# x tiles first, weight casts by 1 MB pieces, the mixed unit's result stored once (two-layer hybrid decoder, 8 cores)

**Profile.** The page is one execution under the profiler, slowest core; times in us unless marked ns, Lnnn a source line. Parts: engine busy times, 40 slices in busy tenths (PEclk is TensorE's granted clock), DMA queues, the critical chain, the costliest instruction groups (busy, mean ns, idle before and its releaser), DMA issues.

```text
span 2217.6 us, 51822 instructions; the slowest of 8 cores (2191.0 to 2217.6 us)
## 1 busy us (share of the span) xinstructions
PE 1816.4 (82%) x19452; PEld 955.8 (43%) x19452; DVE 1103.8 (50%) x1940; ACT 1020.2 (46%) x1788; POOL 532.0 (24%) x828
## 2 busy tenths in 40 slices
PE   3788897796878899778967997789679769799887
PEld 1344443353333454334533552345435646345433
DVE  2344554453255554635646546455544536564453
ACT  3453565231376533615565335254633545633451
POOL 2331322100122210302144014242330321320230
PEclk9999999898999999989989998999889989999999
DMA  9999849969855766893565345955554954373354
GB/s 216 225 198 215 182 119 194 165 161 204 234 132 208 163 135 189 178 241 106 168 166 131 101 158 134 242 140 144 184 169 138 328 210 167 106 239 125 96 176 161
DMA packets 101395, 385.31 MB, mean 174 GB/s; under 512 B 10848, under 2 KB 11488, under 8 KB 96480
## 3 DMA queue, kind: packets, MB, share of 16 engines
q1 hardware_dynamic: 70256, 260.75, 37.1%
q0 software_dynamic: 30896, 121.25, 28.1%
HBM read 397.29 MB, written 97.52 MB: 223 GB/s over the span
## 4 chain that ended last, share of the span: by engine, by line
PE 46%; DMA 18%; ACT 12%; issue 11%; DVE 8%; POOL 4%; another core or an unknown queue 1%; SPq 1%; DVEq 0%; ACTq 0%; POOLq 0%
PE dense L766 22%; PE dense L761 10%; PE solve L789 7%; PE comm L789 3%; DMA sb_xr<-x 3%; DMA wsc_three<-sb_wbuf 2%; ACT L221 2%; PE dense L763 2%; DMA wsc_four<-sb_wbuf 1%; DMA wsc_out<-w_out_p 1%; DMA sb_wbuf<-w_in_p 1%; DMA sb_xt<-x 1%; DMA sb_wbuf<-wsc_three 1%; DMA sb_xt<-x_scratch_a 1%; ACT sb_xn L1009 1%
## 5 line engine op out<-in xcount | busy, mean ns | idle before, releaser
L766 PE MATMUL dense<-sb_hT,sb_wbuf 128*128 128x512 bf16 (+3 forms) x4608 | 1011.3, 370 | 106.6 <-DVE sb_rk L1280 30.1
L766 PEld LDWEIGHTS dense<-sb_hT,sb_wbuf 128*128 128x128 bf16 x4608 | 432.5, 101 | 544.5 <-issue 194.7
L761 PE MATMUL dense<-sb_wbuf,sb_yT 128*128 128x512 bf16 x1408 | 339.2, 391 | 27.7 <-DMA sb_wbuf<-wsc_out 9.9
L761 PEld LDWEIGHTS dense<-sb_wbuf,sb_yT 128*128 128x128 bf16 x1408 | 130.7, 100 | 183.3 <-issue 49.1
L789 PE MATMUL solve<-sb_PR 64*64 64x64 bf16 (+1 forms) x5632 | 149.0, 202 | 57.6 <-issue 18.9
L221 ACT ACT_TABLE_LOAD x144 | 184.8, 1283 | 3.6 <-PEq L444 1.1
L789 PEld LDWEIGHTS solve<-sb_PR 64*64 64x64 bf16 x5632 | 128.8, 110 | 124.4 <-issue 123.8
L1327 DVE TENSOR_TENSOR sb_PR<-solve,sb_cb 128x512 bf16<-128x512 f32 x256 | 164.1, 682 | 36.3 <-PE solve L789 36.0
L1080 ACT ACTIVATE dense<-dense 128x512 f32<-128x512 f32 x88 | 51.2, 582 | 256.9 <-DVE sb_hT L1286 256.9
L1676 POOL TENSOR_TENSOR sb_Hf<-sb_hs,sb_sC 128x256 f32<-128x256 f32 x64 | 44.8, 700 | 477.8 <-DVE sb_hs L1360 477.6
L1128 ACT CAST sb_PR<-solve 128x512 bf16<-128x512 f32 x160 | 93.9, 587 | 123.9 <-PE solve L789 111.5
(11 more groups left out here) (191 smaller groups left out, 2535.0 us busy)
## 6 DMA issues: line engine op xcount, KB each, us to landing
sb_wbuf<-wsc_four SPq DMA_DIRECT2D x132, 512.0 KB, 6.0
sb_wbuf<-wsc_three SPq DMA_DIRECT2D x93, 512.0 KB, 4.8
sb_wbuf<-wsc_out SPq DMA_DIRECT2D x80, 512.0 KB, 5.0
sb_wbuf<-w_in_p POOLq DMA_DIRECT2D x47, 512.0 KB, 12.3
wsc_four<-sb_wbuf SPq DMA_DIRECT2D x32, 512.0 KB, 13.6
wsc_out<-w_out_p POOLq DMA_DIRECT2D x8, 2048.0 KB, 26.8
wsc_four<-w_in_p POOLq DMA_DIRECT2D x8, 2048.0 KB, 23.4
sb_xt<-x SPq DMA_DIRECT2D x9, 1024.0 KB, 9.4
```

Source lines behind the costliest of these rows:

```text
L761: mm = e.matmul(P[:, :], lhsT=yT[:, k, c * 128:(c + 1) * 128], rhs=wide(k), start=s_, stop=t_)
L766: mm = e.matmul(P[:, 0:m], lhsT=wt[:, k, :], rhs=hh[:, k, tn - m:tn], start=s_, stop=t_)
```

**Starting point.**

- median of 3 runs: 2227.16 us (2217.75, 2227.16, 2356.44)
- the profiled execution, its own time: 2219.15 us
- span of its slowest core (core 7): 2217.6 us
- spans of the 8 cores: 2191.0 to 2217.6 us
- TensorE matmul busy: 1816.4 us (82%)
- VectorE, ScalarE, GpSimd busy: 1103.8, 1020.2, 532.0 us
- HBM read, written (core 7): 397.29 MB, 97.52 MB
- chain that ended last, by engine: PE 46%, DMA 18%, ACT 12%, issue 11%, DVE 8%, POOL 4%

**Computes.**

```python
D_MODEL, BATCH, SEQ, DEPTH = 2048, 4, 2048, 2

def hybrid_layer(x, pre_w, post_w, w_in, ..., w_out):
    h = rms_norm(x, pre_w)
    proj = h @ w_in                                   # 2048 -> 6016 columns
    za, zb, zc, zd, gate = jnp.split(proj, SPLITS, axis=-1)
    ya = rwkv7_mixer(token_shift(za, mu), ...)        # delta-rule state, carried along the sequence
    yb = swa_sink_attention(zb, sinks)                # window 128
    yc = pool_mixer(zc, pool_w, pool_scale)           # causal windows 2/4/8/16
    yd = spatial_gating(zd, sgu_norm_w, sgu_w, sgu_b) # chunks of 128 tokens
    y = jnp.concatenate([ya, yb, yc, yd], axis=-1) * jax.nn.silu(gate)
    return x + rms_norm(y @ w_out, post_w)

def reference(x, ...):
    h = x
    for l in range(DEPTH):
        h = hybrid_layer(h, ...)                      # parameters of layer l
    return h
```

**Change tried.** At the start, the three small parameter loads and the first three weight pieces are no longer issued ahead of the x tiles: the first weight piece is issued after the sum of squares of tile 0, the next ones after tiles 1, 2 and 3, and the small parameters last. For unit 0 the sum of squares of tile i+1 now stands ahead of the scaling of tile i. The 21 casts become 79 casts of one piece each (1 MB read, 0.5 MB written), spread evenly over the chunks of twelve stretches; each group of columns has its own scratch tensor, and a load waits for its group's last piece. `x_scratch_b` is now the first 1536 rows of the output tensor, so unit 5's result is stored once; the host picks the rows from there.

```diff
@@ -34,7 +34,7 @@
 LAST_LIGHT = 6
 MIX = 5
 JOIN = 7
-OUT_ROW = {5: 0, 7: 512, 8: 768}
+OUT_ROW = {7: 1536, 8: 1792}
 
 X1_AT = {0: ("a", 0), 1: ("b", 0), 3: ("b", 512), 5: ("b", 1024)}
 NW = 3
@@ -162,9 +162,9 @@
     t = np.zeros((128, NI), np.uint32)
     l = 0 if half else 1
     for names in (G3, G4, OUTS):
-        for n, g in enumerate(names):
+        for g in names:
             for j in range(parts(g)):
-                t[:, IX["w", g, j]] = ((l * len(names) + n) * parts(g) + j) * 128 + p
+                t[:, IX["w", g, j]] = (l * parts(g) + j) * 128 + p
     for u, first in XROWS.items():
         for i in range(ntile(u)):
             t[:, IX["x", u, i]] = first[half] + i * 128 + p
@@ -340,13 +340,21 @@
             n0, ns = base[LAST_LIGHT] - 2, 6
         if u == JOIN + 1:
             n0, ns = b0 - 22, 5
-        for i in range(ntile(u)):
-            if u and i == 0:
-                put(n0 - 4, "nx", u)
-            put(n0 + ns * i if u else -1, "na", u, i)
-            put(n0 + ns * i + 2 if u else -1, "nb", u, i)
-            for h in range(2):
-                put(n0 + ns * i + 4 + h if u else -1, "nt", u, i, h)
+        for i in range(ntile(u) + 1):
+            if u == 0:
+                if i < ntile(u):
+                    put(-1, "na", u, i)
+                if i:
+                    put(-1, "nb", u, i - 1)
+                    for h in range(2):
+                        put(-1, "nt", u, i - 1, h)
+            elif i < ntile(u):
+                if i == 0:
+                    put(n0 - 4, "nx", u)
+                put(n0 + ns * i, "na", u, i)
+                put(n0 + ns * i + 2, "nb", u, i)
+                for h in range(2):
+                    put(n0 + ns * i + 4 + h, "nt", u, i, h)
         if u == MIX:
             put(base[LAST_LIGHT - 2] + 4, "mr")
             put(b0, "mz")
@@ -461,11 +469,9 @@
     cb_d = din("cbf", [128, NCB], BF16)
     eye_d = din("eye_pairs", [128, 64], BF16)
     cf_d = din("cf32", [128, 132])
-    out_d = nc.dram_tensor("out", [1280, D], F32, kind="ExternalOutput").ap()
-    wsc3 = nc.dram_tensor("wsc_three", [L * 5 * 3 * 128, 2048], BF16).ap()
-    wsc4 = nc.dram_tensor("wsc_four", [L * 8 * 4 * 128, 2048], BF16).ap()
-    wsco = nc.dram_tensor("wsc_out", [L * 4 * 4 * 128, 2048], BF16).ap()
-    x1_d = {"a": nc.dram_tensor("x1_scratch_a", [1024, D], F32).ap(), "b": nc.dram_tensor("x1_scratch_b", [1536, D], F32).ap()}
+    out_d = nc.dram_tensor("out", [2304, D], F32, kind="ExternalOutput").ap()
+    wsc = {g: nc.dram_tensor("wsc_" + g, [L * parts(g) * 128, 2048], BF16).ap() for g in G3 + G4 + OUTS}
+    x1_d = {"a": nc.dram_tensor("x1_scratch_a", [1024, D], F32).ap(), "b": out_d[0:1536, :]}
 
     def sb(stk, name, shape, dt=F32):
         return stk.enter_context(nc.sbuf_tensor("sb_" + name, list(shape), dt))
@@ -584,7 +590,7 @@
     casts += [(1, g) for g in ("X", "A0", "A1", "A2", "A3", "C", "GA", "GB", "GC", "Q", "GD", "VD", "U", "O0", "O1", "O2", "O3")]
 
     STORED = [g for g, _ in GIN if g not in ()]
-    LATER = [(0, "O%d" % m) for m in range(4)] + [(0, g) for g in ()] + [(1, g) for g in ('X', 'A0', 'A1', 'A2', 'A3', 'C', 'GA', 'GB', 'GC', 'Q', 'GD', 'VD', 'U', 'O0', 'O1', 'O2', 'O3')]
+    LATER = [(0, "O%d" % m) for m in range(4)] + [(1, g) for g in ('X', 'A0', 'A1', 'A2', 'A3', 'C', 'GA', 'GB', 'GC', 'Q', 'GD', 'VD', 'U', 'O0', 'O1', 'O2', 'O3')]
     d_cast = {lg: sig("dma_cast%d%s" % lg, 16) for lg in casts}
 
     EMPTIED = {"nt": [v_nrm], "pp": [a_pre, v_pre], "rw": [v_rw], "ru": [a_rw], "rh": [v_rw, a_rw], "gn": [v_gn, a_gn],
@@ -610,21 +616,14 @@
         k = GOFF[g][0] // 128 + j
         return win_d[l, k:k + n]
 
-    def scratch(g):
-
-        if g[0] == "O":
-            return wsco, 4, int(g[1])
-        return (wsc3, 5, G3.index(g)) if g in G3 else (wsc4, 8, G4.index(g))
-
-    def w_bf16(l, g, j=0, n=1):
-        t, names, k = scratch(g)
-        r0 = ((l * names + k) * parts(g) + j) * 128
-        return t[r0:r0 + n * 128, :]
+    def w_bf16(l, g, j):
+        r0 = (l * parts(g) + j) * 128
+        return wsc[g][r0:r0 + 128, :]
 
     def written(q, l, g, j):
 
         if (l, g) in LATER:
-            q.wait_ge(d_cast[l, g], "done")
+            q.wait_ge(d_cast[l, g], parts(g) - 1)
         else:
             q.wait_ge(d_ws[PI[0, g, j] % NP], (0, g, j))
 
@@ -1495,17 +1494,19 @@
               "sv": dve_sv, "sw": dve_sw, "sg": dve_sg, "fo": dve_fo}
 
 
-    def cast(q, n):
-        k = parts(n[1])
-        q.e.dma_start(out=w_bf16(*n, 0, k).rearrange("(c p) n -> p c n", c=k), in_=w_f32(*n, 0, k).rearrange("c p n -> p c n")).then_inc(*d_cast[n].hit("done"))
-
-
-    CAST_IN = [(1, "A0"), (1, "A2"), (0, "O0"), (0, "O1"), (1, "GA"), (1, "GB"), (1, "GC"), (1, "C"), (1, "VD"), (3, "X")]
-    CAST_IN += [(3, "A2"), (1, "O1"), (3, "GA"), (3, "Q"), (3, "VD"), (4, "X"), (4, "A3"), (5, "GA"), (5, "GC"), (5, "C")]
-    CAST_IN += [(5, "VD")]
-    assert len(CAST_IN) == len(LATER)
+    def cast(q, l, g, j):
+        q.e.dma_start(out=w_bf16(l, g, j), in_=w_f32(l, g, j)[0]).then_inc(*d_cast[l, g].hit(j))
+
+
+    QUEUE = [(l, g, j) for l, g in LATER for j in range(parts(g))]
+    SPANS = [((0, 'GD', 0), (0, 'U', 3), 1), ((1, 'X', 0), (1, 'A3', 2), 10), ((0, 'O0', 0), (0, 'O3', 3), 8), ((1, 'GA', 0), (1, 'U', 3), 15), ((2, 'X', 0), (2, 'A3', 2), 2), ((3, 'X', 0), (3, 'A3', 2), 8), ((1, 'O0', 0), (1, 'O3', 3), 5), ((3, 'GA', 0), (3, 'U', 3), 5), ((4, 'X', 0), (4, 'A3', 2), 6), ((5, 'X', 0), (5, 'A3', 2), 9), ((3, 'O0', 0), (3, 'O3', 3), 5), ((6, 'X', 0), (6, 'C', 3), 5)]
+    CAST_AT = {}
+    for first, last, n in SPANS:
+        ks = [k for k in range(CKI[first], CKI[last] + 1)]
+        for i in range(n):
+            CAST_AT.setdefault(ks[i * len(ks) // n], []).append(QUEUE.pop(0))
+    assert not QUEUE
     X_COPY = ("A0", "A2", "GB", "Q")
-    CAST_AT = {CKI[ug + (min(c for u, g, c in CKI if (u, g) == ug),)]: lg for ug, lg in zip(CAST_IN, LATER)}
 
     def first_load(q, k):
 
@@ -1524,11 +1525,6 @@
 
     def pool_prog(q):
         e = q.e
-        for n, (o_, i_) in enumerate(((wua, wua_d), (poolw, poolw_d), (wsT, wsT_d))):
-            flat = o_[:].rearrange("p l n -> p (l n)") if n == 0 else o_[:].rearrange("p l g n -> p (l g n)")
-            e.dma_start(out=flat, in_=i_[:, 0:L * 512]).then_inc(*d_small.hit("all"))
-        for k in range(3):
-            first_load(q, k)
         for i, tl in enumerate((Hf, Hb, carry, kx, hist, va)):
             e.memset(tl[:], 0.0).then_inc(*g_set.hit(i))
         q.wait_ge(g_set, 5)
@@ -1551,15 +1547,19 @@
         q.wait_ge(v_nrm, (u, i, "q"))
         e.tensor_tensor(out=sm[:, o0 + 3:o0 + 4], in0=sm[:, o0 + 2:o0 + 3], in1=mhalf[:, 0:1], op=ALU.pow).then_inc(*g_nrm.hit((u, i)))
         if u == 0:
-            for k in ((), (3,), (4, 5), (6, 7))[i]:
+            for k in ((0,), (1, 2), (3, 4), (5, 6, 7))[i]:
                 first_load(q, k)
+            if i == 3:
+                for n, (o_, i_) in enumerate(((wua, wua_d), (poolw, poolw_d), (wsT, wsT_d))):
+                    flat = o_[:].rearrange("p l n -> p (l n)") if n == 0 else o_[:].rearrange("p l g n -> p (l g n)")
+                    e.dma_start(out=flat, in_=i_[:, 0:L * 512]).then_inc(*d_small.hit("all"))
 
     def pool_ck(q, e, it):
         _, n, u, g, c, h = it
         k = CKI[u, g, c]
         if h == 0:
-            if k in CAST_AT:
-                cast(q, CAST_AT[k])
+            for l_, g_, j_ in CAST_AT.get(k, ()):
+                cast(q, l_, g_, j_)
             return
         l, tn = state(u), tok(u)
         for k in freed(u, g, c):
@@ -1597,7 +1597,7 @@
         q.wait_ge(p_ck, LASTG[PIECES[k - NP]])
         for l in range(L):
             written(q, l, g, j)
-        gather(q, wbuf[k % NP][:, :], scratch(g)[0][:, :], IX["w", g, j]).then_inc(*d_wm[k % NP].hit((u, g, j)))
+        gather(q, wbuf[k % NP][:, :], wsc[g][:, :], IX["w", g, j]).then_inc(*d_wm[k % NP].hit((u, g, j)))
 
     def rows_written(q, u, i):
 
@@ -1955,5 +1955,5 @@
             m[nm] = np.ascontiguousarray(np.concatenate([m[nm], m[nm][third:third + 1]], 0))
         in_maps.append(m)
     res = run_bass_kernel_spmd(nc, in_maps, core_ids=list(range(8)))
-    out = np.stack([np.concatenate([res.results[2 * b]["out"], res.results[2 * b + 1]["out"][512:]], 0) for b in range(4)], 0)
+    out = np.stack([np.concatenate([res.results[2 * b]["out"][1024:], res.results[2 * b + 1]["out"][1536:]], 0) for b in range(4)], 0)
     return out.astype(np.float32)
```

**Forecast.** TensorE is busiest, but the change acts on transfers and pays only where a transfer ends a wait last. 3 + 4 + 6 + 6 = 19 us off 2219, minus perhaps 3 for later stretches: 2203 us, range 2175 to 2226.

**After the run.** Change in run time: -1.1%.

| | before | after |
|---|---|---|
| the profiled execution, its own time | 2219.15 us | 2195.55 us |
| span of its slowest core | 2217.6 us (core 7) | 2193.5 us (core 4) |
| spans of the 8 cores | 2191.0 to 2217.6 us | 2180.2 to 2193.5 us |
| median of 10 runs | 2235.16 us | 2236.92 us |
| ratio of the times, 95% interval | | 0.9888 (0.9834 to 0.9943) |

The medians hold executions in which one die ran at a lower clock; the ratio leaves them out. By the ratio the change takes 1.1%, some 25 us.

The account below looks back on a forecast made before the run.

Parts of the forecast that it names:

- 6 us for the store: Store of unit 5's result at 1762 us, 15.87 us on the chain: without its twin, 6 us less.
- 4 + 6 - 3 = 7 us for the casts: Output projection's weight wait 4 us, residual load at 515 us 6 us, minus perhaps 3 us for later stretches.
- 3 us for the start: First projection starts 7 us earlier; full DMA engines from 45 to 135 us take most back, 3 us stay.
- The step: The prediction's reasoning, which priced four places: the start, the output projection's weights, the residual load and unit 5's store.
- the output projection's wait for weights: Wait of 9.3 us for the output projection's first weights, behind a cast burst: half expected to go, 4 us.
- the residual load: Load of 37.68 us at 515 us, tied to a 22.7 us wait for a normalised tile: thinner traffic may save 6 us.
- less 3 us elsewhere: Later stretches, where some casts now fall beside loads that were alone: perhaps 3 us lost.
- The strongest way to the other side: First weight pieces late behind x, last output projection pieces stall TensorE: 10 us each, ending at 2240 us.

**Why the prediction was right in its sum and wrong in its terms.**

The prediction gave 2203 us (2175 to 2226) and a change of less than 2%; the profiled execution took 2195.55 us, the ratio is 0.9888 (0.9834 to 0.9943), some 25 us. The main cause of the gain is the single store of unit 5's result: put into the kernel before by itself it gives 0.9901 (0.9864 to 0.9938), 22 us. The spread casts by themselves give 0.9943 (0.9911 to 0.9975), 13 us, and the new start by itself 1.0038 (1.0006 to 1.0069), 8 us the other way. The intervals of the first two overlap, so their order is likely and not certain. The product of the three is 0.988, the ratio of the whole change. With start and store together the kernel measured 0.9933; against that the casts are worth 0.9888 / 0.9933 = 0.9955, and the store is worth 0.9933 / 1.0038 = 0.9895 on top of the start. The parts add up, as far as single ratios with intervals of 0.3 to 0.6% to each side can show it.

Against these the prediction's terms were 6 us for the store, 4 + 6 - 3 = 7 us for the casts and 3 us for the start. Two were too small and one had the wrong sign, so that the sum of 16 us came near is in part luck. (In what follows X, A, Q and VD are groups of projection columns, worked through in that order within a unit of 256 or 512 tokens; times at a place are means of the 8 cores.)

**The store: the mechanism held, the size was too small.** The step said that the store of 15.87 us on the chain, freed of its twin, gives 6 us. It fell to 10.63 us there, but TensorE gained 10.3 us between unit 7's X and VD chunks, and 12.5 us with the store changed alone. The row of 15.87 us was the second copy itself, which the fetch of the next x tile waited for without need. The missing part is what else shares the DMA engines in this stretch: on the mean of the 8 cores the wait for weights fell from 6.8 us to nothing, and the wait for ScalarE's read-out of the Q chunks, which stands behind the next unit's x tile, from 16.8 to 7.9 us. The sum counted one transfer, and not the loads beside it. The Trainium skill states in DMA: Bandwidth & Descriptors, section Issuing engines are not separate DMA queues, that transfers started by different engines run on the same 16 DMA engines and interleave. The trace agrees: with the second of SyncE's stores gone, the wait for the weight loads went from 6.8 us to nothing, and GpSimd's fetch of x on core 7's chain took 7.56 us instead of 8.43. Of the 22 us of the ratio the traces locate 12.5: over the timed executions that the ratio counts, the cores' spans fell by 12.8 us on their mean (2216.1 to 2203.3 us), the time of the slowest core by 16 us (2235.5 to 2219.2 us). What the ratio has beyond that stays open.

**The start: too much kept, and given back on two paths that the step did not name.** The step said that the first projection starts 7 us earlier and that full DMA engines take back all but 3 us. It started 10.8 us earlier, and 0.2 us of it was left at 275 us. The first cause is not the bytes but an order: the three small parameter loads now come last in GpSimd's queue, the one of wsT takes 36.68 us and lands at 66.2 us, and VectorE has a multiplication with it ahead of the emptying of A0's chunks. TensorE stood 13.6 us for it. The prediction had read the diff's move of these loads and priced none of it.

With the loads issued two x tiles earlier and nothing else changed, that wait went, and 8.1 us of lead were there at 134 us. It was gone by 263 us, and now the full DMA engines took it, as the step had it, but through GpSimd. GpSimd may load a weight piece only when the store of an older piece has freed its buffer, and it does its update of the recurrent state behind these loads. The store that the load at 180 us waits for landed at 178.8 us, against 179.9 us in the kernel before, so the update started at 182.1 us, against 183.0 us, although TensorE stood 8 us further. VectorE waited 9.8 to 13.9 us for the update on every core (at most 6.1 us before), and TensorE at the end of that row of waits. Of the 9.6 us that TensorE lost between 163 and 275 us, 3.4 us are this wait and 2.0 us are longer pauses in which the profile names nothing that it waits for; another 3.1 us are longer busy time, at a mean granted clock of 0.92 instead of 0.95.

The traces show what ends the pauses. Over the eight kernels, 348 of TensorE's 405 pauses of this kind that are longer than 2 us end 1.2 to 1.8 us after a packet of 16384 bytes has landed on the instruction queue; of its 3047 other waits of that length only 94 do. Runtime: NRT & Kernel Launch of the Trainium skill, section Instruction fetch mechanics, says that an engine's sequencer fetches its instructions by its own DMA queue, in blocks of 16 KiB (256 instructions), mostly hidden. The traces agree on the queue and the blocks (161 packets, 2.64 MB), but here the fetch is not hidden: between 135 and 280 us the pauses over 2 us add up to 8.8 us a core with the small loads early and to 6.8 us in the kernel before. Whether the full DMA engines delay the blocks no run separates. Why the start by itself is 0.4% slower instead of equal also stays open.

**The casts: the mechanism held, the size was a net of larger pieces.** The step expected 4 us from the output projection's wait for weights and 6 us from the residual load, less 3 us elsewhere. From the start of that output projection to its end TensorE gained 13.6 us: the wait for weights fell from 6.7 to 0.3 us and the one for read-outs from 10.5 to 2.8 us. But 10.0 us had been lost just before, in unit 1's X and A chunks, and a TensorE that comes 10 us later waits less; the two together are +3.6 us. The loss came as ten pieces now start with unit 1's first chunk, while the last stores of unit 0's weights are still under way; one of these stores took 18.94 us, and the weight loads behind it in SyncE's queue left TensorE waiting 12.9 us. The stretch after the output projection, up to unit 1's VD, gave 7.0 us, as the wait behind the residual load and store fell from 14.8 to 1.2 us, while ScalarE's Q read-outs now took 12.6 us of it. The prediction had tied the residual load to the longest wait for a normalised tile, 22.7 us. That was a misreading: that wait is for the very first x tile and ends at 22.7 us, and what stood behind the residual load was VectorE's sb_Wb, 16.7 us on core 7. Another 15.7 us were lost from unit 1's VD (627 us) to its output projection's end (884 us), where casts now lie beside loads of x that were alone; the wait for normalised tiles, from 4.2 to 8.0 us between 655 and 736 us, is part of it, the rest was not taken apart. 13 us came back up to 1495 us. The prediction's term for such losses, 3 us, was far too small. With the same small pieces issued in bursts at the old places, beside the new start and the single store, the kernel measured 0.9969 (0.9932 to 1.0007) against 0.9888 (0.9834 to 0.9943) with the pieces spread, and the gains up to 627 us and after 884 us were gone, so it is the spreading that pays.

**The strongest way to the other side** was late weight pieces at the start and late pieces of the output projection. Neither came: weight pieces cost TensorE at most 0.5 us in the first 275 us, and the output projection's weights were in time (0.3 us). What did come late was a small load that no term had, and the weights of unit 1's A chunks at 349 us, a place that the prediction had not looked at.

**What to carry to other kernels.**

When loads are put in a new order, look for the first reader of each one that moved back, also for the small ones: an in-order engine that waits for a small parameter which is needed only much later stops everything behind it. The same holds for an engine that waits for a free buffer before it issues a load: here GpSimd's share of the arithmetic stood behind that wait, and so the pace of the stores set TensorE's. A transfer that is taken away from a full stretch can give back more than its own time (here 12.5 us, where its row on the chain got 5 us shorter), since the loads beside it get shorter too; a transfer that is only moved takes its cost along, so the stage that it moves to has to be priced like the one that it leaves.

**What the runs showed that was not expected.**

Splitting 21 large casts in 79 small ones gained nothing by itself (bursts of pieces with the new start and store 0.9969, the large casts with the same start and store 0.9933, with overlapping intervals); it only makes spreading possible. And a lead of 8 us can be lost in a stretch of full DMA engines with hardly a wait of TensorE for data from DMA: with the small loads early, core 4's TensorE paused for 3.64 and 5.29 us until a block of instructions had come, and for 4.95 us behind ScalarE, VectorE and GpSimd, which stood at the store of a weight piece.
